# The query projection's head: shift and scale in quarters of the model, query weights in quarters of K, c issued by ScalarE

### What is the reference?

```python
mod = silu(c) @ ada_w + ada_b                  # (6144), in six parts of 1024
shift, scale = mod[0:1024], mod[1024:2048]
h = layer_norm(x) * (1 + scale) + shift        # (256, 1024)
p = h @ w_in + b_in                            # (256, 8728); q is columns 0 to 1023
...                                            # attention branches, MoE, the second block
```

### What does the change do?

Before, the first 12 MB of weights came as six transfers of 2 MB. Now they come as four rounds. A round is one ring slot of modulation columns for a quarter of the model (256 columns of the shift and 256 of the scale, two transfers of 1 MB), and a quarter of K (two chunks) of each of the two query tiles (two transfers of 1 MB in all). One PSUM bank takes the modulation of a quarter, VectorE adds the bias for it, four small products turn it into columns, and query products for these two chunks follow. The modulation of the next quarter and its columns stand between the query products of the present one. The bias rows are laid out to match. The statistics of x no longer all wait for c on VectorE: the first half's statistics come before the strip is made. The column c is issued by ScalarE's queue instead of GpSimd's. The vectors' transposes now use two banks of their own. Some semaphores were reused elsewhere and two unused helpers deleted; that is left out below.

```diff
@@ -227,12 +227,11 @@
 
         w = []
         wi, bi = A["w_in"], A["b_in"]
-        for i in (0, 2):
-            w.append(("ada", kxn(A["ada_w"], 512 * i), (8, 512), None))
+        w.append(("mod", None, (8, 512), None))
         for i in range(2):
-            w.append(("q", kxn(wi, 512 * i), (8, 512), None))
-        for i in (1, 3):
-            w.append(("ada", kxn(A["ada_w"], 512 * i), (8, 512), None))
+            w.append(("q", None, (8, 512), None))
+        for i in range(3):
+            w.append(("mod", None, (8, 512), None))
         late_ada = 4
         for name, c0, n, biased in (("f", 1024, 2, 0), ("v", 2048, 2, 1), ("g", 3072, 2, 1),
                                     ("nq", 4096, 2, 0), ("kvc", 5120, 1, 0), ("kvs", 5632, 1, 1),
...
@@ -645,7 +646,23 @@
                         row, bias = brow[:, (m % 3) * 512:(m % 3) * 512 + 512], bias[0].partition_broadcast(P)
                     sp.dma_start(row[:, 0:bias.shape[1]], bias).then_inc(bloaded[m % 3], 16)
 
-            for n in range(N1 - 1):
+            def mod_quarter(i):
+
+                n = mod_tiles[i]
+                for m in range(2):
+                    sp.dma_start(slot(n, (8, 512))[:, :, 256 * m:256 * m + 256], kxn(A["ada_w"], 1024 * m + 256 * i, 256))\
+                        .then_inc(loaded[n % RING], 16)
+
+            def q_quarter(i):
+
+                for m, n in enumerate(q_tiles):
+                    sp.dma_start(slot(n, (8, 512))[:, 2 * i:2 * i + 2, :], kxn(wi, 512 * m)[:, 2 * i:2 * i + 2, :])\
+                        .then_inc(up_loaded[i + 1] if i < 3 else loaded[n % RING], 16)
+
+            for i in range(4):
+                mod_quarter(i)
+                q_quarter(i)
+            for n in range(RING, N1 - 1):
                 plain_tile(n)
             for r in range(2):
                 is_full(sp, jU(HEADS - 1, r))
...
@@ -795,14 +812,12 @@
                 nc.gpsimd.dma_start(dst, src, **how).then_inc(S(name), 16)
 
             load(cst[:], A["cst"][:, 0:CST["until"][0]], "constants_loaded")
-            load(ccol[:, 0:8], A["c"].rearrange("a (k p) -> p (a k)", p=P), "c_loaded",
-                 allow_slow_non_contiguous=True)
-
             def rows(name):
                 return A[name].rearrange("a (r p) -> (a r) p", p=P)
 
             pool.wait_ge(S("mod_cleared"), 1)
-            load(mod1[0:4, :], A["ada_b"][0, 0:2048].rearrange("(r n) -> r n", r=4), "mod_bias_loaded")
+            load(mod1[0:4, :].rearrange("r (h n) -> r h n", h=2), A["ada_b"][0, 0:2048].rearrange("(h r n) -> r h n", h=2, r=4),
+                 "mod_bias_loaded")
             asked = [0]
 
             def rsqrt(dst, src):
...
@@ -1042,6 +1057,8 @@
             def ident_bias(dst, src, bias):
                 return nc.scalar.activation(dst, src, ACT.Identity, bias=bias)
 
+            nc.scalar.dma_start(ccol[:, 0:8], A["c"].rearrange("a (k p) -> p (a k)", p=P), allow_slow_non_contiguous=True)\
+                .then_inc(S("c_loaded"), 16)
             act.wait_ge(S("c_loaded"), 16)
             nc.scalar.activation(ccol[:, 0:8], ccol[:, 0:8], ACT.Silu).then_inc(S("c_silu"), 1)
             def parts(j, dst, i):
...
@@ -1050,20 +1067,19 @@
                 frees(nc.scalar.copy(dst[:, i // 2, (i % 2) * 512:(i % 2) * 512 + 512], bank(j)), j)
 
             for j in (0, 2):
-                act.wait_ge(S("modc_ready"), j // 2 + 1)
+                act.wait_ge(S("modc_ready"), j + 1)
                 is_full(act, jH(j))
                 for i in range(2):
                     k = 2 * j + i
                     ins = nc.scalar.activation(hT[:, k, :], v3(bank(jH(j)), 2)[:, i, :], ACT.Identity,
                                                bias=modc[:, k:k + 1], scale=modc[:, 8 + k:9 + k])
                 frees(ins, jH(j))
-            j = J("modcb")
-            is_full(act, j)
-            for i, r in enumerate(VROWS):
-                o = 16 + sum(VROWS[0:i])
-                ins = nc.scalar.copy(colv[:, i * 128:i * 128 + r], bank(j)[:, o:o + r])
-            frees(ins, j)
-            is_out(act, j)
+            for m, j in enumerate((J("vec"), J("vecb"))):
+                is_full(act, j)
+                for i in (2 * m, 2 * m + 1):
+                    ins = nc.scalar.copy(colv[:, i * 128:i * 128 + VROWS[i]], bank(j)[:, i % 2 * 128:i % 2 * 128 + VROWS[i]])
+                frees(ins, j)
+                is_out(act, j)
             act.wait_ge(S("forget_in"), 1)
             nc.scalar.activation(lb, lb, ACT.Sigmoid).then_inc(S("forget_out"), 1)
             def pair(job, j, dst, func, stack_col):
...
@@ -1585,14 +1601,15 @@
             pe.wait_ge(S("constants_loaded"), 16)
             pe.wait_ge(S("slide_ready"), 1)
 
-            def modulation(j, i, c, first, last):
-
-                n = tile("ada")
+            def modulation(j, i):
+
+                n = mod_tiles[i]
+                pe.wait_ge(loaded[n % RING], 32)
                 for k in range(KC):
                     q = k % 4
-                    ins = mm(bank(j)[32 * q:32 * q + 32, :], c[:, k, 7 - i:39 - i], slot(n, (8, 512))[:, k, :],
-                             first and k < 4, last and k >= 4)
-                return ins
+                    ins = mm(bank(j)[32 * q:32 * q + 32, :], slide[:, k, 7 - i:39 - i], slot(n, (8, 512))[:, k, :],
+                             k < 4, k >= 4)
+                ins.then_inc(S("quarter_steps"), 1)
 
             def mod_rows(name, i0):
...
@@ -1600,65 +1617,73 @@
                     j = job(name, i)
                     fills(mm(bank(j), C("fold")[:, i0 + i:i0 + i + 1].to_broadcast([P, P]), mod2), j)
 
-            def turned_pair(name):
-
-                for i in range(2):
-                    b, j = job(name, i), i + 2 * (name == "hTb")
-                    for c in range(2):
-                        for t in range(TT):
-                            k = 2 * j + c
-                            ins = nc.tensor.transpose(bank(b)[:, c * 256 + t * P:c * 256 + (t + 1) * P],
-                                                      xn[:, t, k * P:(k + 1) * P], ident)
-                    fills(ins, b)
-
-            def columns(j, rows):
-
+            def turned_pair(j):
+
+                b = start(jH(j))
+                for c in range(2):
+                    for t in range(TT):
+                        k = 2 * j + c
+                        ins = nc.tensor.transpose(bank(b)[:, c * 256 + t * P:c * 256 + (t + 1) * P],
+                                                  xn[:, t, k * P:(k + 1) * P], ident)
+                fills(ins, b)
+
+            def columns(j, i):
+
+                pe.wait_ge(S("xn_ready"), i + 3)
                 for k in range(4):
-                    ins = mm(bank(j)[:, 4 * k:4 * k + 4], rows[:, k * P:(k + 1) * P], C("fold")[:, 0:4])
-                return ins
-
-            def q_products(i, wt, k0):
-
-                for c in range(4):
-                    o = bank(J("q", 2 * i + c // 2))[:, c % 2 * 256:c % 2 * 256 + 256]
-                    for k in range(k0, k0 + 4):
-                        ins = nc.tensor.matmul(o, wt[:, k, c * P:(c + 1) * P], hT[:, k, :], start=k == 0 and c % 2 == 0,
-                                               stop=k == KC - 1, skip_group_check=True)
-                    if k0 and c % 2:
-                        fills(ins, J("q", 2 * i + c // 2))
-
-            j = job("mod")
-            modulation(j, 0, slide, True, False)
+                    ins = mm(bank(j)[:, 4 * i + k:4 * i + k + 1], mod0[:, k * P:(k + 1) * P], C("fold")[:, i:i + 1])
+                ins.then_inc(S("quarter_steps"), 1)
+
+            def q_products(m, i, chunks):
+
+                n = q_tiles[m]
+                if i < 3:
+                    pe.wait_ge(up_loaded[i + 1], 32)
+                else:
+                    pe.wait_ge(loaded[n % RING], 16)
+                for c in chunks:
+                    j = J("q", 2 * m + c // 2)
+                    o = bank(j)[:, c % 2 * 256:c % 2 * 256 + 256]
+                    for k in (2 * i, 2 * i + 1):
+                        ins = nc.tensor.matmul(o, slot(n, (8, 512))[:, k, c * P:(c + 1) * P], hT[:, k, :],
+                                               start=k == 0 and c % 2 == 0, stop=k == KC - 1, skip_group_check=True)
+                    if i == 3 and c % 2:
+                        fills(ins, j)
+
+            def vectors_turned(name, m):
+
+                j = job(name)
+                for i in (2 * m, 2 * m + 1):
+                    r = VROWS[i]
+                    ins = nc.tensor.transpose(bank(j)[:, i % 2 * 128:i % 2 * 128 + r], stacks[0:r, i, :], ident[0:r, 0:r])
+                fills(ins, j)
+
+            wpos[0] = RING
             pe.wait_ge(S("xn_ready"), 2)
-            turned_pair("hT")
-            fills(modulation(j, 2, slide, False, True), j)
-            is_out(pe, j)
-            j = job("modc")
-            fills(columns(j, mod0), j)
+            for i in range(2):
+                turned_pair(i)
```

(114 more changed lines are left out.)

### What did one profiled run look like?

The page is one execution under the profiler, slowest core; times in us unless marked ns, Lnnn a source line. Parts: engine busy times, 40 slices in busy tenths (PEclk is TensorE's granted clock), DMA queues, the critical chain, the costliest instruction groups (busy, mean ns, idle before and its releaser), DMA issues.

```text
span 1606.0 us, 27041 instructions
## 1 busy us (share of the span) xinstructions
PE 1312.6 (82%) x11646; PEld 736.8 (46%) x11646; DVE 458.3 (29%) x972; ACT 281.3 (18%) x629; POOL 136.8 (9%) x291
## 2 busy tenths in 40 slices
PE   5999999999999888778777699887886756665665
PEld 4765887778554333223223278677532212221221
DVE  1246346431553222222222244653500000000001
ACT  0101224650021111011101113332211101101010
POOL 4000013000000000000000004122100000000000
PEclk9999999999999889888889889999998788878888
DMA  9799665134379999999999690310999999999997
GB/s 347 283 389 339 194 228 199 55 107 171 145 304 423 428 426 428 429 428 428 429 428 427 277 345 32 98 56 9 412 391 427 427 428 428 428 428 428 428 428 295
DMA packets 87526, 513.98 MB, mean 320 GB/s; under 512 B 9561, under 2 KB 13962, under 8 KB 62738
## 3 DMA queue, kind: packets, MB, share of 16 engines
q1 hardware_dynamic: 83346, 502.84, 77.3%
q0 software_dynamic: 3424, 9.27, 1.6%
q10 hardware_dynamic: 672, 0.65, 0.1%
HBM read 507.84 MB, written 3.15 MB: 318 GB/s over the span
## 4 chain that ended last, share of the span: by engine, by line
PE 53%; DMA 42%; issue 2%; DVE 2%; ACT 1%; SPq 1%; DVEq 0%; POOL 0%; ACTq 0%
PE ps L1528 41%; DMA arena<-in_w_e_down 19%; DMA ring<-in_exp_w 19%; PE ps L2331 4%; DMA ring<-in_w_e_up 2%; PE ps L1625 2%; DMA ring<-in_w_in 1%; PE ps L1828 1%; PE ps L2103 1%; PE ps L1779 0%; SPq L660 0%; PE ps L1775 0%; PE ps L2593 0%; PE ps L2344 0%; PE ps L1580 0%
## 5 line engine op out<-in xcount | busy, mean ns | idle before, releaser
L1528 PE MATMUL ps<-ring,arena 128*32 128x512 f32 (+4 forms) x1844 | 268.3, 651 | 100.7 <-DMA ring<-in_exp_w 84.7
L1528 PE MATMUL ps<-ring,hTs 128*32 128x512 f32 (+2 forms) x992 | 214.1, 631 | 42.0 <-DMA ring<-in_w_e_up 25.0
L1528 PE MATMUL ps<-hTs,ring 128*128 128x256 f32 (+1 forms) x992 | 215.3, 381 | 0.0
L1528 PEld LDWEIGHTS ps<-ring,arena 128*32 128x32 f32 (+1 forms) x1844 | 81.8, 128 | 267.7 <-issue 181.0
L1528 PEld LDWEIGHTS ps<-hTs,ring 128*128 128x128 f32 (+1 forms) x992 | 182.8, 188 | 29.4 <-issue 5.0
L1528 PE MATMUL ps<-arena,vv 128*32 128x512 f32 (+1 forms) x464 | 77.4, 793 | 88.3 <-DMA arena<-in_w_e_down 83.9
L1528 PEld LDWEIGHTS ps<-ring,hTs 128*32 128x32 f32 (+1 forms) x992 | 76.4, 136 | 150.8 <-issue 103.5
L3176 DVE COPY hTs<-ps 64x512 f32<-64x512 f32 x32 | 22.2, 693 | 259.5 <-PE ps L1528 259.4
L1528 PE MATMUL ps<-arena,hTs 128*32 128x512 f32 x480 | 93.8, 627 | 0.0
L1251 ACT COPY arena<-ps 128x512 f32<-128x512 f32 x32 | 18.7, 585 | 387.8 <-PE ps L2081 387.8
L1528 PEld LDWEIGHTS ps<-arena,vv 128*32 128x32 f32 (+1 forms) x464 | 15.6, 131 | 134.5 <-DMA arena<-in_w_e_down 90.6
(11 more groups left out here) (483 smaller groups left out, 1492.7 us busy)
## 6 DMA issues: line engine op xcount, KB each, us to landing
ring<-in_exp_w SPq DMA_DIRECT2D x91, 2048.0 KB, 21.7
arena<-in_w_e_down SPq DMA_DIRECT2D x28, 2048.0 KB, 25.7
ring<-in_w_e_gate SPq DMA_DIRECT2D x24, 2048.0 KB, 31.3
ring<-in_w_e_up SPq DMA_DIRECT2D x24, 2048.0 KB, 38.1
ring<-in_w_in SPq DMA_DIRECT2D x22, 2048.0 KB, 13.8
ring<-in_ada_w SPq DMA_DIRECT2D x12, 2048.0 KB, 15.9
arena<-in_w_e_up SPq DMA_DIRECT2D x8, 2048.0 KB, 35.0
arena<-in_w_e_gate SPq DMA_DIRECT2D x8, 2048.0 KB, 34.8
```

The lines of the kernel that those rows point to most:

```text
L1528: return nc.tensor.matmul(o, lhsT, rhs, start=start, stop=stop)
```

### What were the times without the change?

| what | us |
|---|---|
| time, median of 3 executions (1613.81 to 1615.25) | 1614.07 |
| span of the profiled execution (its own time wasn't given) | 1606.0 |
| TensorE busy in the span | 1312.6 (82%) |
| VectorE busy / ScalarE busy / GpSimd busy | 458.3 / 281.3 / 136.8 |
| share of the chain that ended last: TensorE / transfers | 53% / 42% |
| mean rate of the transfers | 320 GB/s |

### What did the forecast say?

TensorE was taken to bound the head. Gain: 3.9 (earlier start) + 2.5 (gap) + 3.1 (low clock) - 1.9 (modulation) - 2.1 (columns) = 5.5 us, from 1614.07 to 1608.6 us; range 1604.8 to 1612.6.

### Faster or slower?

Change in run time: +0.31%.

The changed kernel takes 1616.26 us (median of 13 executions, 1611.21 to 1620.17) against 1610.77 us (median of 13, 1606.53 to 1615.25) for the kernel before, run beside it. The ratio is 1.0031, with a 95% interval of 1.0021 to 1.0041: about 5 us slower, where 5.5 us faster than 1614.07 us was forecast (ratio 0.9966). The profiled execution took 1616.26 us; its span is 1614.4 us, and 1606.0 us before.

What follows compares the result with a forecast made beforehand.

Steps and rivals of the forecast that it cites:

- The step that failed: After query products begin near 20.7 us, only 38.5 us of TensorE work was said to be left in the head.
- The earlier start: Start of the query products in the head: near 20.7 instead of 24.63 us, a gain of 3.9 us.
- The normalised x: Ahead of the query products: about 3 us earlier, near 11.7 instead of 14.75 us, as statistics start before c arrives.
- The first modulation: Between the transposes and the addition, ahead of the query products: one slow modulation, taken as 3.6 us.
- TensorE's work: From the first query product on: 38.5 us of work, with low clock behind the first gap staying, 1.7 us.
- its four terms: TensorE work left: 28 us query, three modulations at 1.92, three sets of columns at 1.05, 2 of transposes.
- The vanishing second gap and its low clock: Around the second shift and scale: a 2.5 us gap disappears behind products, and the low clock after it, 3.1 us.
- the term for the clock: After the second gap: the low clock of 0.82 over 17 us goes away, worth 3.1 us.
- The named way to the other side: In the head: c lands later or 1 KB rows arrive slowly, quarters wait, clock drops; about 6 us more, 1615 us.
- Time saved in the head moves the rest forward: From 24.6 to 520 us waits run through TensorE almost unbroken, so head savings should move every later stage forward unshortened.

Runs made afterwards that it cites:

- All four kernels with an altered head: Changed kernel; it with two stacks' transposes put ahead; it with c issued by GpSimd; kernel before with all stacks' transposes late: ratios 1.0031, 0.9986, 1.0030, 1.0039.
- the fourth: The changed kernel with the column c issued by GpSimd again instead of ScalarE: 1614.68 us, ratio 1.0030 to the kernel before.

### Why was the prediction wrong?

The forecast was 1608.6 us, with a 7% chance of slower. The kernel became 5.5 us slower (ratio 1.0031, interval 1.0021 to 1.0041). The forecast was 5.5 us below 1614.07 us, the median of three executions; thirteen executions of the kernel before gave 1610.77 us. So the forecast of the gain missed by 11 us, more than the 7.7 us between the two absolute times.

**The main cause of the measured outcome.** The change splits the transposes of the four vector stacks (small vectors, loaded as rows and turned into columns) and puts the last two behind the last query products. ScalarE has to copy these stacks, and run a sigmoid on them with a table load of 1.28 us, before its program lets it empty the query banks. The next products of TensorE (the small ones for the relative bias, "rel") need exactly those banks. So TensorE, which had finished the query products and these transposes 3.8 us earlier than before, stood still for 3.17 us, then ran at half clock for most of 6.4 us. The f products, which follow rel, started 0.6 us later than before, and a long run of 324 products 2.7 us later (357.20 against 354.49 us). With only these two transposes put back ahead of the last query products, and all else of the change kept, the kernel took 1608.00 us: 8.3 us less than the changed one, 2.7 us less than before (ratio 0.9986). With the transposes of all four stacks moved behind the query products in the kernel before, and nothing else, it took 1617.15 us, 6.5 us more (ratio 1.0039); TensorE stood still for 3.32 us there, though the query biases came late too.

**The step that failed** is the one that said that after the first query product only 38.5 us of TensorE work is left. It counted TensorE's work and let the next stage follow at once. Nothing was asked about the banks that the next stage writes, who empties them, and what stands ahead of that in that engine's program. The transposes were counted only as work, within 2 us for all transposes, wherever they stand; their place cost 3.17 us of pause and, with the low clock after it, 6.1 us up to the long run of 324 products (it starts at 357.20 us, and at 351.08 us with the two transposes put back).

**The earlier start** was forecast at 3.9 us and measured at 3.4 (24.63 to 21.26 us). The normalised x was expected 3 us earlier and came 1.4 us earlier (13.38 against 14.75), because the strip made from c still stands ahead of the second half's statistics on VectorE, and c, issued by ScalarE at 0.74 us, let the activation start only at 8.96 us; issued by GpSimd it was 8.57 before. The first modulation took 2.54 us instead of the 3.6 assumed, which gave most of it back. One reading of the kernel before was off too. The forecast had the query products start when shift and scale reach the hidden state. The trace names the transfer of the query weights as the last to end: it landed at 24.49 us, when ScalarE's scaling had ended at 24.05 us. The start could move by 3.4 us because the change brought the first query weights earlier as well.

**TensorE's work** was forecast as 38.5 us and 1.7 of low clock, 40.2 in all; its four terms add up to 38.9, so 40.6. From 21.26 us to the end of the last transposes at 62.44 us it took 41.2. The first 16 query records, most of them at half clock, took 6.51 us where the last 32 took 7.10 us at full clock: 3.0 us lost and not 1.7. The sets of columns came at 0.79 us each instead of 1.05 (0.8 less in all), the transposes at 1.5 us instead of 2, and the full-clock part of the query products came out 0.8 us longer than in the estimate of 28 us. Close to the estimate, with errors that partly cancel.

**The vanishing second gap and its low clock**, the gap around the second shift and scale at 46 to 49 us, was right: between 28.1 and 62.4 us the clock was 1.00 and TensorE never idle. The gap was put at 2.5 us; in the trace TensorE was idle for 0.81 and 1.51 us there. And the term for the clock, 3.1 us, was taken from one trace; a second trace of the kernel before had half clock for 3.4 instead of 6.8 us there, and 0.90 over 49 to 66 us instead of 0.82, so 1.7 us. A stretch of low clock varies by that much between executions of one program.

**The named way to the other side**, a late c and slow 1 KB rows, did not happen: TensorE waited for no piece after the query products began. The time given for it, 1615 us, was near the measured one by luck, as the loss came from elsewhere.

**Time saved in the head moves the rest forward**: borne out up to 354 us, and by the medians. With the transposes put back, the long run of 324 products started 3.4 us earlier than in one trace of the kernel before and 2.4 earlier than in the other, and the kernel was 2.7 us faster. Further on single traces no longer show it: near 1010 us the same work starts 2.9 us earlier than in the first of these traces and at the same time as in the second (1010.46 us).

**What stays open**: of the changed kernel's 5.5 us, its trace shows 2.7 up to the long run at 354 us (3.7 against the second trace of before). The rest, 2 to 3 us, is behind; the interval of the ratio alone spans 3.2 us. All four kernels with an altered head need about 3 us more than the two traces of the kernel before for the stage between 1013 and 1177 us. In three of them the last 13.8 us of it ran at a granted clock of 0.75 instead of 1.00, which is about 2 us (64 products took 9.08 instead of 7.11 us with the transposes put back); the fourth loses its time ahead of that. No run shows whether the change has a part in it.

### What carries over to other kernels?

When work is moved on the bottleneck engine, follow each moved result to its reader and ask what stands behind it in that engine's program: ScalarE, which ran its program in order, waited 7.07 us for two small late transposes and held back all the banks that it would have emptied. The Trainium skill ("Perfetto Trace Analysis", section "Matmuls") has independent groups of products rotate through banks so that ScalarE or VectorE can empty one during the next; here emptying took 0.84 us for each bank, unseen while it overlapped and 3.17 us of TensorE when it was held back. And price a pause of TensorE with the slow clock behind it: here 3.17 us of pause became 6.1 us.

### What did the runs show of the hardware?

- A pause of 3.2 us on TensorE after 34 us of work at full clock was followed by a granted clock of 0.55 over the next 6.4 us; the six rel records took 2.29 us there and 1.13 without the pause.
- The same program shows stretches of half clock of different length at the same place: 6.8 and 3.4 us in two traces of the kernel before, each beginning in the pause of 1.5 us ahead of the last query products.
- The column c (1,024 elements of 4 bytes) let the activation start 8.2 us after ScalarE issued it at 0.74 us, and 6.6 us after GpSimd issued it at 1.97 or 1.99 us. Issued 1.2 us earlier by ScalarE, it let the activation start 0.4 us later; no run separates the queue from the time of issue.
- While the modulation came in rows of 1 KB and not of 2 KB, 356 GB/s were moved between 21.3 and 24.7 us, against 377 between 24.6 and 28.0 us before. Other transfers ran beside both, so this is no price of the row size. No product waited for a piece.
